# A decoder trunk on one core: the order of the first loads, split token rows, and identity matmuls while TensorE waits

**Profiler page.** One profiled execution on the slowest core, in us unless ns is written; L12 is line 12 of the kernel. 1 busy time (PEld: TensorE's weight loads), 2 busy tenths in 40 slices (PEclk: granted clock), 3 DMA queues, 4 the chain that ended last, 5 costly groups with the idle time before them and its releaser, 6 DMA issues.

```text
span 2218.2 us, 45074 instructions
## 1 busy us (share of the span) xinstructions
PE 2182.8 (98%) x19575; PEld 2132.3 (96%) x19575; DVE 900.5 (41%) x1368; ACT 794.7 (36%) x1484; POOL 948.9 (43%) x798
## 2 busy tenths in 40 slices
PE   8999999999999999999999999999999999999998
PEld 7999999999898999999999999999998899999998
DVE  6333301666456733321173332026654666333113
ACT  5333322534344633332253333235243535333222
POOL 3744444433324444444454444444332344444442
PEclk9999999999999999999999999999999999999999
DMA  4333323322233233323233333333223133323232
GB/s 122 91 92 90 102 85 88 86 69 64 63 91 97 84 94 91 86 84 90 77 98 87 88 89 95 94 84 79 72 61 99 53 115 87 90 86 91 81 90 77
DMA packets 386181, 191.94 MB, mean 87 GB/s; under 512 B 31344, under 2 KB 384896, under 8 KB 385984
## 3 DMA queue, kind: packets, MB, share of 16 engines
q1 hardware_dynamic: 385984, 189.06, 30.7%
HBM read 180.26 MB, written 8.75 MB: 85 GB/s over the span
## 4 chain that ended last, share of the span: by engine, by line
PE 91%; DVE 5%; ACT 2%; DMA 1%; POOL 0%; issue 0%; SPq 0%; DVEq 0%; ACTq 0%
PE ps L796 83%; PE ps L1023 1%; DVE xn_lo L1843 1%; DVE numer L2291 1%; DVE x L1857 1%; DMA w_raw<-in_w_in 1%; DVE y_ffn L1853 1%; POOL w_lo L713 0%; DVE ps L1879 0%; ACT w_hi L1360 0%; ACT xn_hi L1371 0%; DVE x L1884 0%; DVE proj L2126 0%; PE ps L1131 0%; PE ps L1173 0%
## 5 line engine op out<-in xcount | busy, mean ns | idle before, releaser
L713 POOL TENSOR_TENSOR w_lo<-w_raw,w_hi 128x512 fp32r<-128x512 f32 (+1 forms) x680 | 885.1, 1306 | 1234.3 <-ACT w_hi L1360 1233.0
L796 PE MATMUL ps<-xn_hi,w_hi 128*128 128x272 f32 x3904 | 857.4, 293 | 12.6 <-DVE xn_lo L1843 7.3
L796 PE MATMUL ps<-xn_hi,w_lo 128*128 128x272 f32 x3904 | 841.3, 289 | 0.0
L796 PE MATMUL ps<-xn_lo,w_hi 128*128 128x272 f32 x3904 | 838.7, 288 | 0.0
L1360 ACT ACTIVATE w_hi<-w_raw 128x512 fp32r<-128x512 f32 (+1 forms) x680 | 416.4, 614 | 1053.7 <-PE ps L796 987.9
L796 PEld LDWEIGHTS ps<-xn_hi,w_hi 128*128 128x128 f32 x3904 | 627.0, 189 | 35.6 <-issue 18.2
L796 PEld LDWEIGHTS ps<-xn_lo,w_hi 128*128 128x128 f32 x3904 | 628.0, 189 | 0.3
L796 PEld LDWEIGHTS ps<-xn_hi,w_lo 128*128 128x128 f32 x3904 | 624.2, 189 | 0.0
L796 PE MATMUL ps<-h_hi,w_hi 128*128 128x272 f32 x1344 | 292.2, 288 | 0.0
L796 PE MATMUL ps<-h_lo,w_hi 128*128 128x272 f32 x1344 | 291.5, 288 | 0.0
L796 PE MATMUL ps<-h_hi,w_lo 128*128 128x272 f32 x1344 | 291.5, 288 | 0.0
(11 more groups left out here) (330 smaller groups left out, 1307.4 us busy)
## 6 DMA issues: line engine op xcount, KB each, us to landing
w_raw<-in_ffn_w_gate SPq DMA_DIRECT2D x168, 256.0 KB, 2.9
w_raw<-in_ffn_w_up SPq DMA_DIRECT2D x168, 256.0 KB, 2.8
w_raw<-in_ffn_w_down SPq DMA_DIRECT2D x160, 256.0 KB, 2.8
w_raw<-in_w_in SPq DMA_DIRECT2D x120, 256.0 KB, 2.8
w_raw<-in_w_out SPq DMA_DIRECT2D x32, 256.0 KB, 2.9
s_c<-in_state_mlstm_C SPq DMA_DIRECT2D x8, 512.0 KB, 5.8
out_c_s<-s_c SPq DMA_DIRECT2D x8, 512.0 KB, 5.2
tok_in<-in_x_prompt SPq DMA_DIRECT2D x4, 512.0 KB, 4.1
```

Of the source, the lines that this page charges most:

```text
L713: pool.tensor_tensor(w_lo[:, n % RING, 0:m], w_raw[:, n % RAW, 0:m], w_hi[:, n % RING, 0:m].bitcast(F32), ALU.subtract).then_inc(w_split, 1)
L796: mm = pe.matmul(pair(p)[:, a, :], w[:, q, ws], z[:, k, half(a)], start=(k == 0 and w is w_hi and z is hi), stop=(k == chunks - 1 and w is ...
```

**Starting point.**

| | us |
|---|---|
| median of 3 runs | 2218.82 (2214.09 to 2220.65) |
| profiled execution, own time | 2219.95 |
| its span | 2218.2 |
| TensorE matmul busy | 2182.8 (98%) |
| VectorE / ScalarE / GpSimd busy | 900.5 / 794.7 / 948.9 |

**Task.**

```python
def swiglu(x, w_gate, w_up, w_down):
    return (jax.nn.silu(x @ w_gate) * (x @ w_up)) @ w_down
...
def decoder_layer(x, state, norm_gains, ffn1_w_gate, ffn1_w_up, ffn1_w_down, w_in, gla_w_lr, gla_b_lr,
...
    x = x + 0.5 * rmsnorm(swiglu(rmsnorm(x, g[0]), ffn1_w_gate, ffn1_w_up, ffn1_w_down), g[1])
    mix, new_state = token_mixer(rmsnorm(x, g[2]), state, w_in, gla_w_lr, gla_b_lr, gla_norm, hgrn_lb,
                                 hgrn_norm, mlstm_i_bias, mlstm_f_bias, mlstm_norm, w_out)
    x = x + rmsnorm(mix, g[3])
    x = x + 0.5 * rmsnorm(swiglu(rmsnorm(x, g[4]), ffn2_w_gate, ffn2_w_up, ffn2_w_down), g[5])
```

**Modification.** Tiles 0 and 1 come first, then 16 rows of tile 2, then three weight blocks, then the other 112 rows of tile 2, tile 3 and the samples. The gains and the other parameter rows are issued from ScalarE's queue, and have semaphores of their own: `pe_start` waits for the gains alone. TensorE multiplies the identity with itself 12 times before the gains are there, and 12 times again after the first tokens. Tile 2 is turned whole a second time within the opening, with tile 3, the parameter rows and the samples. The arithmetic on the logits moves behind them, and ScalarE's exponential into the second half of the opening; ScalarE splits two weight blocks ahead of the first `xn_hi`, and the third after two of them.

```diff
--- before.py
+++ after.py
@@ -313,6 +313,8 @@
             return s
 
         const_ready = sem("const_ready")
+        gains_arrived = sem("gains_arrived")
+        x_early = sem("x_early")
         par_arrived = sem("par_arrived")
         par_turned = sem("par_turned")
         par_kept = sem("par_kept")
@@ -466,7 +468,10 @@
             return ap.rearrange("p (c n) -> p c n", n=P)[:, 0:n, :]
 
         MASKS_DONE = 4 + 60
-        PAR_DMAS = 8
+        PAR_DMAS = 7
+        GAINS = DEPTH * 6 * DC
+        EARLY = HT - 2 * P
+        WARM = 12
         KS = float(DKC) ** -0.5
         O_LINEAR = [AV, AV + 1, BI, BI + 1]
         G_LINEAR = [AG, AG + 1, BG, BG + 1]
@@ -501,28 +506,35 @@
 
         def sync_start(sp):
 
+            def tokens(j, r0=0):
+                sp.dma_start(tok_in[r0:P, j, :], I["x_prompt"][0, j * P + r0:j * P + P, :]).then_inc(x_loaded[j], 16)
+
+            tokens(0)
+            tokens(1)
+            sp.dma_start(tok_in[0:EARLY, 2, :], I["x_prompt"][0, 2 * P:2 * P + EARLY, :]).then_inc(x_early, 16)
+            for n in range(RAW):
+                sync_load(sp, n)
+            tokens(2, EARLY)
+            tokens(3)
+            sp.dma_start(tok_in[0:NS, NCH, :], I["x_sample"].rearrange("b t d -> (b t) d")).then_inc(x_loaded[NCH], 16)
+
+        def act_load_gains(act):
+
+            act.dma_start(par_raw[0:GAINS, :], I["norm_gains"].rearrange("l g (c p) -> (l g c) p", p=P)
+                          ).then_inc(gains_arrived, 16)
+
+        def act_load_rows(act):
+
             def rows(r, cols, src):
-                sp.dma_start(par_raw[r:r + DEPTH, cols], src).then_inc(par_arrived, 16)
-
-            def tokens(j):
-                sp.dma_start(tok_in[:, j, :], I["x_prompt"][0, j * P:j * P + P, :]).then_inc(x_loaded[j], 16)
-
-            sp.dma_start(par_raw[0:DEPTH * 6 * DC, :], I["norm_gains"].rearrange("l g (c p) -> (l g c) p", p=P)
-                         ).then_inc(par_arrived, 16)
-            tokens(0)
-            sp.dma_start(par_raw[LOGIT:LOGIT + 2 * DEPTH, :], I["hgrn_lb_logits"].rearrange("l (c p) -> (l c) p", p=P)
-                         ).then_inc(par_arrived, 16)
+                act.dma_start(par_raw[r:r + DEPTH, cols], src).then_inc(par_arrived, 16)
+
+            act.dma_start(par_raw[LOGIT:LOGIT + 2 * DEPTH, :], I["hgrn_lb_logits"].rearrange("l (c p) -> (l c) p", p=P)
+                          ).then_inc(par_arrived, 16)
             rows(BLR, slice(0, P), I["gla_b_lr"])
             for side in (slice(0, 64), slice(64, P)):
                 rows(HEAD, side, I["gla_norm"])
                 rows(HEAD + DEPTH, side, I["hgrn_norm"])
             rows(HEAD + 2 * DEPTH, slice(0, P), I["mlstm_norm"])
-            tokens(1)
-            tokens(2)
-            for n in range(RAW):
-                sync_load(sp, n)
-            tokens(3)
-            sp.dma_start(tok_in[0:NS, NCH, :], I["x_sample"].rearrange("b t d -> (b t) d")).then_inc(x_loaded[NCH], 16)
 
         def sync_layer(sp, l):
 
@@ -810,12 +822,24 @@
                 mm = pe.matmul(pair(3)[:, a, :], ones[:], acc[:, half(a)], start=True, stop=True)
             mm.then_inc(xsq_done, 1)
 
-        def pe_tokens(pe, j):
-
-            w = P if j < NCH else NS
-            pe.wait_ge(x_loaded[j], 16)
+        def pe_warm(pe):
+
+            for _ in range(WARM):
+                pe.matmul(ps[:, 6, 0:P], ident[:], ident[:], start=True, stop=True)
+
+        def pe_tokens(pe, j, rows=P):
+
+            w = rows if j < NCH else NS
+            if j == 2:
+                pe.wait_ge(x_early, 16)
+            if rows == P:
+                pe.wait_ge(x_loaded[j], 16)
             for c in range(DC):
-                if j < NCH:
+                if j == 2 and rows < P:
+                    dst = ps[:, 4, c * rows:c * rows + rows]
+                elif j == 2:
+                    dst = ps[:, 3 + 2 * (c // 4), (c % 4) * P:(c % 4) * P + P]
+                elif j < NCH:
                     dst = ps[:, 2 * j + c // 4, (c % 4) * P:(c % 4) * P + P]
                 else:
                     dst = ps[:, 1, c * NS:c * NS + NS]
@@ -825,10 +849,21 @@
         def pe_start(pe):
 
             pe.wait_ge(const_ready, 4)
+            pe_warm(pe)
+            pe.wait_ge(gains_arrived, 16)
+            pe.transpose(ps[:, 7, 0:GAINS], par_raw[0:GAINS, :], ident[0:GAINS, 0:GAINS]).then_inc(par_turned, 1)
+            pe_tokens(pe, 0)
+            pe_tokens(pe, 1)
+            pe_tokens(pe, 2, EARLY)
+            pe_warm(pe)
+
+        def pe_later_tokens(pe):
+
+            pe_tokens(pe, 2)
+            pe_tokens(pe, 3)
             pe.wait_ge(par_arrived, 16 * PAR_DMAS)
-            pe.transpose(ps[:, 7, 0:NPAR], par_raw[0:NPAR, :], ident[0:NPAR, 0:NPAR]).then_inc(par_turned, 1)
-            for j in range(3):
-                pe_tokens(pe, j)
+            pe.transpose(ps[:, 1, 256:256 + NPAR], par_raw[0:NPAR, :], ident[0:NPAR, 0:NPAR])
+            pe_tokens(pe, NCH)
 
         def pe_opening(pe, v, n0):
 
@@ -838,9 +873,10 @@
                 if v:
                     pe.wait_ge(y_kept, before(KEPT, v) - (0 if a else (1, 1, 3)[s]))
                 elif a == 0:
-                    pe.wait_ge(x_kept, 6)
+                    pe.wait_ge(x_kept, 5)
                 else:
-                    pe.wait_ge(x_kept, 9)
+                    pe.wait_ge(x_kept, 10)
+                    pe.wait_ge(par_kept, 2)
                 for k in range(DC):
                     if k < 6:
                         pe.wait_ge(xn_ready, turn_index(v, a, k) + 1)
@@ -852,8 +888,7 @@
                     if a == 1 and k == 3:
                         mm.then_inc(w_used, OPEN)
                     if a == 0 and k == 3 and v == 0:
-                        pe_tokens(pe, 3)
-                        pe_tokens(pe, NCH)
+                        pe_later_tokens(pe)
                     if a == 0 and v and k == (4, 4, 5)[s]:
                         pe_post_sum(pe, v - 1, 1)
                 pe.wait_ge(xn_ready, turn_index(v, a, DC - 1) + 1)
@@ -1365,9 +1400,9 @@
             if v:
                 act.wait_ge(x_updated, turn_index(v - 1, a, k) + 1)
             elif a == 0:
-                act.wait_ge(x_kept, 5 + k // 4)
+                act.wait_ge(x_kept, 5)
             else:
-                act.wait_ge(x_kept, 9)
+                act.wait_ge(x_kept, 10)
             act.activation(xn_hi[:, k, half(a)], x[:, k, half(a)], ACT.Copy, scale=gain(l, 2 * s, k)).then_inc(xn_hi_ready, 1)
 
         def act_x_square(act, k):
@@ -1422,6 +1457,10 @@
             act_x_square(act, 0)
             act_x_high(act, v, 1, 6)
             act_x_square(act, 1)
+            if v == 0:
+                act.wait_ge(lb_step, 2 * DEPTH)
+                for l in range(DEPTH):
+                    act.activation(lb_e[:, l, :], lb_e[:, l, :], ACT.Exp).then_inc(lb_step, 1)
             act_x_high(act, v, 1, 7)
             act_high(act, n + 6)
             act_x_square(act, 2)
@@ -1502,14 +1541,15 @@
 
         def act_start(act):
 
-            act.wait_ge(lb_step, 2 * DEPTH)
-            for l in range(DEPTH):
-                act.activation(lb_e[:, l, :], lb_e[:, l, :], ACT.Exp).then_inc(lb_step, 1)
+            act_load_gains(act)
+            act.preload_act_table_set("natural_log_exp_and_others")
+            act_load_rows(act)
             act.wait_ge(par_kept, 1)
-            act.preload_act_table_set("natural_log_exp_and_others")
+            act_high(act, 0)
+            act_high(act, 1)
             for k in range(DC):
-                if k % 3 == 0:
-                    act_high(act, k // 3)
+                if k == 2:
+                    act_high(act, 2)
                 act_x_high(act, 0, 0, k)
             for n in range(3, RING):
                 act_high(act, n)
@@ -1913,17 +1953,30 @@
 
             def tokens(j):
 
-                dve.wait_ge(x_turned, j + 1)
+                dve.wait_ge(x_turned, 1 + (j if j < 2 else j + 1))
                 if j == NCH:
                     dve.tensor_copy(x[:, :, SEQ:T], ps[:, 1, 0:DC * NS].rearrange("p (c n) -> p c n", n=NS)).then_inc(x_kept, 1)
                     return
+                skip = EARLY if j == 2 else 0
                 for b in range(2):
-                    dve.tensor_copy(x[:, 4 * b:4 * b + 4, j * P:j * P + P],
-                                    ps[:, 2 * j + b, :].rearrange("p (c n) -> p c n", n=P)).then_inc(x_kept, 1)
+                    src = ps[:, 3 + 2 * b if j == 2 else 2 * j + b, :]
+                    dve.tensor_copy(x[:, 4 * b:4 * b + 4, j * P + skip:j * P + P],
+                                    src.rearrange("p (c n) -> p c n", n=P)[:, :, skip:P]).then_inc(x_kept, 1)
 
             dve.wait_ge(par_turned, 1)
-            dve.tensor_copy(par[:], ps[:, 7, 0:NPAR]).then_inc(par_kept, 1)
-            dve.wait_ge(par_kept, 1)
+            dve.tensor_copy(par[:, 0:GAINS], ps[:, 7, 0:GAINS]).then_inc(par_kept, 1)
+            tokens(0)
+            tokens(1)
+            dve.wait_ge(x_turned, 3)
```

(15 more changed lines are left out.)

**After the run.** The kernel needs nearly the same time, 0.45% less.

The changed kernel took 2207.24 us (median of 5 runs, 2206.17 to 2209.33), the kernel before, run beside it, 2217.81 us (2214.09 to 2220.65): ratio 0.9955, 95% interval 0.9944 to 0.9967, 10.6 us less. The forecast was 5.3 us less.

What follows compares the result with a forecast made beforehand. TensorE was taken to bound the kernel, with only the opening changing: 5.0 (earlier stream) + 1.3 (clock) - 1.0 (transposes, parameters) = 5.3 us off, giving 2213.5 us, 80% range 2209.0 to 2217.5.

Steps and rivals of the forecast that it cites:

- Nothing behind the opening changes.: After about 25 us: TensorE hardly waits, so time won or lost before then is carried to the end whole.
- The steady stream of matmuls was to start 5 us earlier.: In the opening: xn_hi starts 3.2 us earlier, third w_lo ends near 12 us, so the stream starts about 5 us earlier.
- The clock was to give 1.3 us, two thirds of 2.0.: Opening's 30 matmuls: 3.8 instead of 5.77 us if the clock is kept, 2.0 us more; two thirds counted, 1.3.
- Eight more transposes and the late parameters were to cost 1 us.: Inside the stream: they cost about 1 us, at the 1.48 us that 16 transposes took before.
- The way to slower: In TensorE's stream: late token rows or weight blocks 3 to 5 lower the clock, costing some 8 us: 2222 us.

**Why the prediction was wrong.**

The forecast was 2213.5 us, 5.3 us less, in a range of 2209.0 to 2217.5; the kernel took 2207.24, against 2217.81 for the kernel before in the same comparison. The direction was right, the size was half of what was measured, and the time fell out of the range. The main cause of the 10.6 us is in two parts. The opening gave 4.3 us: TensorE's steady run behind it starts at 20.35 instead of 24.61 us in the traces. The larger part, about 6 us in the medians and 7.5 us in the traces, came hundreds of microseconds later, where the program is the same. What is shown of it is that the length of TensorE's code matters: the change puts 114 instructions ahead of the rest, and so moves later instruction fetches to other places among the weight transfers. The kernel before with 114 idle instructions added, and no other change, was 4.4 us faster (2212.2 us) though its opening was 0.4 us slower. That this is the whole of the 6 us is not shown.

**"Nothing behind the opening changes."** This is the step that failed. It took the work behind the opening as a block that only moves. Its instructions are the same, but when its code is fetched is not. Before, a fetch of 16 KB fell beside three transfers of the output projection's weights. The block that was on its way landed after 4.62 us; its split stands ahead of other work of ScalarE, on which VectorE's product `s_c` depends, and TensorE waited 2.0 us for `s_c` at 704 us. The granted clock was then 0.55 in the 3 us from 707 (15 matmuls where 26 fit at full clock). In the traces, the lead of the changed kernel grows at this wait by 2.1 us, and by 1.5 us more in the slow stretch. Some 20 us later a wait for `xn_lo` was 0.9 us shorter. Eight kernels were traced, old and new, with different numbers of instructions added. The four with 114 more (the changed kernel; the changed kernel with small transposes for the identity products; with the token rows ahead of the weights; the old kernel with 57 small transposes) had no fetch beside that block, which landed after 2.8 to 3.1 us, and no wait for `s_c`. The four with 0, 18 or 256 more had a fetch beside it, landings of 4.3 to 5.0 us, and a wait of 1.6 to 2.3 us.

The Trainium skill ("DMA: Bandwidth & Descriptors", section "Why a DMA increments its semaphore by 16 and not by 1") says that a transfer is split over up to 16 DMA engines which finish independently, and counts as landed once all have. The trace agrees: from 697.8 to 698.2 us, just before the late block landed at 698.28, DMA moved 13 to 21 GB/s, with at most two packets in flight, after 337 GB/s at its height. That the fetch is what held the last engine back is inferred; the trace does not tell on which engine it ran.

**The steady stream of matmuls was to start 5 us earlier.** It started 3.5 us earlier, at 13.87 instead of 17.36 us. The term was too large because the token tiles were taken to be turned by 7.5 us, and the first `xn_hi` to start at 9; it started at 11.01. The 24 passes of the first 12 identity products ran from 2.00 to 7.29 us, at 0.22 us each, and the gains, which had landed near 5.4 us, had to wait behind them. Without the products the gains were turned at 4.92 us, `xn_hi` started at 10.06, and the run of matmuls began at 11.81 us, 5.6 us earlier than before, but at a clock of 0.63 in its first 4 us.

**The clock was to give 1.3 us, two thirds of 2.0.** The 30 matmuls took 4.03 instead of 5.77 us: 1.74, and the granted clock was 1.00 all along. So the part that came of the clock was rather more than the estimate. But the price of it stands in the step above: without the identity products the opening was 4.17 us ahead of before, with them 4.26. In the opening they are worth 0.1 us. As instructions they seem to matter more: the changed kernel without them took 2212.96 us, and 2209.55 with small transposes that only keep the length of the code.

**Eight more transposes and the late parameters were to cost 1 us.** They cost 0.97.

**The way to slower**, weight blocks or token rows that come late and make TensorE wait in its stream, did not happen: the stream from 13.87 us on has no wait for them. Asking for the 112 rows ahead of the weights made the stream behind the opening start 0.9 us later, so this order was worth a small part.

What stays open is the share. The wait for `s_c`, the clock behind it and the shorter wait for `xn_lo` make about 4.1 of the 7.5 us in the traces (2.1, 1.5 and 0.5 net). Against it the changed kernel lost 1.5 us at 553 us, in a stretch at a clock of 0.51 that the kernel before did not have there; each of the two had two such stretches behind its opening, so over the whole trace the clock gave nothing. In the medians, the changed kernel with small transposes was 3.0 us slower with 256 instructions more than with 114 (2212.57 against 2209.55 us). The old kernel was 1.3 us slower by the ratios (0.9986 against 0.998), which is within their intervals. With 256 more it should have lost all of the late gain if placement were everything, and kept 3.1 us (2213.97 against 2217.07 us).

The other steps are not explained. The largest is the 1.9 us of TensorE's wait for VectorE's `n_s` near 438 us, which only the old kernel as it stood had: with 256 instructions more it was gone, though the fetches stood beside the same work within a microsecond. A second wait for `n_s`, near 1533 us, was 0.8 us in the trace of before and 1.8 us in the changed kernel without identity products; in each of the other six traces the waits for `n_s` make at most 0.7 us together. Whether placement or chance decides them, the runs do not tell. Near the wait at 438 us, VectorE's product of 128 x 544 took 3.99 us in the kernel before and 1.55 us in the changed one, with GpSimd splitting weights beside it in both; why was not tried.

**What to carry to other kernels.**

In a kernel that keeps TensorE busy for 98% of 2.2 ms, a difference of one or two tenths of a per cent can come from where the code is fetched. Before such a gain is put down to an edit, add as many idle instructions at the start of the old kernel as the edit adds, and see how much of the gain it shows. Measure the gain of a change at the beginning twice, where its stretch ends and at the end of the trace. Work that keeps the clock up must not stand in front of what the chain waits for.

**What the runs showed of the hardware.**

- One weight transfer of 256 KB landed after 4.3 to 5.0 us in the four kernels that waited for `s_c`, each time with an instruction fetch of 16 KB beside it, against 2.9 us as the median of such loads in the whole kernel. Most fetches cost little: in the kernel before, behind its first 60 us, the 127 weight blocks that had a fetch start while they were on their way landed after 3.15 us in the median, the 534 others after 2.83.
- In three of four traces a wait of TensorE of 2.0 to 2.3 us at some 700 us was followed by about 3 us at the lower clock (0.50 to 0.55 in windows of 3 us); in the kernel before that stretch cost 1.5 us. Behind a wait of 1.6 us in the fourth trace, and one of 1.9 us at 438 us in the kernel before, the clock stayed at 1.00. And it fell without any wait: at 553 and 1642 us in the changed kernel and at 1653 us in the kernel before, TensorE had been busy all through the microseconds ahead. Three of the variants had no such stretch between 23 and 2200 us.
- The granted clock reads 1.00 from 2 to 7 us in the changed kernel, but 24 passes of the identity took 5.29 us there and 2.94 us at 9.66 us. The first record of the clock stands at 7.0 us; ahead of it the durations tell more. The Trainium skill ("TensorE: Matmul & The Clock Gate", section "Part 1: The HAM clock gate") says that the default state is throttled and activity releases it, and these durations agree.
- In the kernel before with 57 small transposes, 16 x 16, these took 1.69 us, 0.03 us each, and the lower clock held longer behind them: 30 matmuls took 6.79 us instead of 5.77.
